# Transformer trunk layer on eight cores: pooling half first in the output projection, mixing ahead of attention, pooled copy on VectorE, more warm-up products

## The chip, the cores and the metric

The kernel runs on the 8 cores of one Trainium2 chip. Each core has TensorE (PE in the profile, with its weight loads as PEld), VectorE (DVE), ScalarE (ACT), GpSimd (POOL) and SyncE (SP), which here issues every DMA. Each engine works through its own list of instructions in the order in which the program gives them, and semaphores order the engines against each other. The metric is the time in device microseconds of the slowest core.

## What is computed

One layer of a streaming encoder on 1024 tokens of width 1024, in float32:

```python
h = rms_norm(x, norm1_g)
u, q, k, v = split(h @ w_in)                     # 512, 512, 128, 128 columns
a = pool_mixer(u)                                # trailing means of 2, 4, 8, 16 tokens minus identity,
                                                 # then a 128x128 map for each of 4 channel groups, times a scale
b = swa_sink_attention(q, k, v)                  # 8 query heads, 2 key heads, own chunk of 64 and the one before
x = x + concat([a, b]) @ w_out                   # 1024 -> 1024
h2 = rms_norm(x, norm2_g)
x = x + square(relu(h2 @ w_up)) @ w_down         # 1024 -> 4096 -> 1024
```

## The kernel before, in words

Each core takes 128 tokens (and the 64 before them as keys and halo) and reads all the weights. SyncE streams the weights in pieces, in the order of the list PIECES, into a ring of 8 buffers of 1 MB; a buffer is loaded again once TensorE has used its piece (the semaphore w_used). The four first loads, the leads, carry x and the weights of the queries.

Nearly every product is made in three passes (`passes`, lines 752 to 754): ScalarE rounds a piece to its high part (`high_part`, line 357, or `half_high`, line 364, for half of a piece), VectorE subtracts that from the piece for the low part (`low_part`, line 537, or `half_low`, line 543), and TensorE multiplies high by high, high by low and low by high. So each piece is worked on by DMA, ScalarE, VectorE and TensorE in turn. Each of the three engines has its order written out by hand, the lists at the end of its block, and an instruction whose input isn't there holds all that stand behind it.

The steps around the change, with their lines:

- TensorE starts with 8 products of a constant tile (`warm_up`, line 972), then the query projection in four parts, one for each lead (`project_q`, line 798), the sums of squares of x (line 980), and the projections of keys and values, of u (`project_u`) and of u's halo of 16 tokens (`project_u_halo`, lines 788 and 789, in four parts).
- Scores (lines 834 and 823) lead to the softmax on VectorE and ScalarE. `transpose_probs` (line 864) turns the probabilities, in two sets; ScalarE copies each out (`copy_pT`, line 443); `attend` (line 873) multiplies by the values. ScalarE takes the high part of the result (`b_high`, line 449) and VectorE the low part (`b_low`, line 657).
- `pool_own` (line 843) and `pool_halo` (line 850) make the pooled channels in one PSUM bank. `copy_pooled` (line 424, on ScalarE) copies them out, `mix` (line 857) maps each group, and `a_high` (line 430, ScalarE) and `a_low` (line 648, VectorE), with one instruction for each of four groups, split the result.
- `project_out(half, dh)` adds to one 512-column half dh of the output the product with one half of w_out's rows: half 0 for the pooling part a, half 1 for the attention part b. Its four pieces are numbered 12 to 15; the first two are split in halves (HALVED), and 14 and 15 whole. Before, the order is attention, pooling, attention, pooling, and the very first block does its eight passes with the high part of b first (lines 885 and 886) and the four with the low part last (line 889).
- After that x1 is added up (`add_x1`, line 663), transposed (line 909), split, and the MLP runs, 48 passes for each 512 hidden columns and a transpose (line 936).

Of the kernel before, what the change touches and what calls it, by code (L numbers as in the profile page):

```python
# [10 lines left out]
ACT = mybir.ActivationFunctionType  # L11
# [4 lines left out]
BANK = 512  # L16
# [5 lines left out]
GROUPS = len(WINDOWS)  # L22
# [6 lines left out]
KT = D // P  # L29
# [15 lines left out]
PIECES = [("Q", j, 0, 2 * BANK) for j in range(4)]  # L45
PIECES += [("K", j, 0, BANK) for j in range(4)]
PIECES += [("P", j, 0, 2 * BANK) for j in range(4)]
FRONT = len(PIECES)
PIECES += [("O", half, dh, 4 * BANK) for dh in range(2) for half in (1, 0)]
UP = lambda fb, kh: ("U", fb, kh, 4 * BANK)  # L50
DOWN = lambda fb: [("D", fb, j, 2 * D) for j in range(2)]
PIECES += [UP(0, 0), UP(1, 0), UP(0, 1), UP(1, 1), UP(2, 0), UP(2, 1)]
# [8 lines left out]

RAW, HIGH = 8, 6
AHEAD = 3
WARM = 8

LEADS = 4
X_WORDS = 2 * KEYS
WHOLE = {AT["Q", j, 0] for j in range(4)}
HALVED = {AT["O", 1, 0], AT["O", 0, 0]}

RING_START = 3
FRONT_SLOT = [None] * LEADS + [(0, j * BANK) for j in range(4)] + [(1 + j // 2, j % 2 * 2 * BANK) for j in range(4)]
# [32 lines left out]
def build_program():  # L105
# [8 lines left out]
    with ExitStack() as ctx:  # L114
# [235 lines left out]
        def _(sc):  # L350
# [8 lines left out]
            def half_high(i, h):  # L359
                landed(sc, i)  # L360
                if held_before(i, HIGH) is not None:
                    sc.wait_ge(w_used, held_before(i, HIGH) + 1)
                words = slice(h * 2 * BANK, (h + 1) * 2 * BANK)
                nc.scalar.activation(hi_of(i)[:, words], raw_of(i)[:, words], ACT.Copy).then_inc(half_hi[i], 1)
# [53 lines left out]
            def copy_u_halo():  # L418
                sc.wait_ge(w_used, done("P", 3, 0))
                nc.scalar.activation(u_halo, bank[UH_B], ACT.Copy, scale=rinv1[:, 2:3]).then_inc(u_copied, 1)  # L420

            def copy_pooled():
                sc.wait_ge(pooled_done, 1)
                nc.scalar.activation(pooled_T, bank[POOLED_B].rearrange("p (g n) -> p g n", g=GROUPS),
                                     ACT.Copy).then_inc(pooled_ready, 1)

            def a_high():
                sc.wait_ge(mix_done, 1)
                for g in range(GROUPS):
                    nc.scalar.activation(abT_hi[:, g, :], bank[MIX_B][:, g * P:(g + 1) * P], ACT.Copy,  # L430
                                         scale=cols[:, C_POOL + g:C_POOL + g + 1]).then_inc(a_hi, 1)

            def exponentials(s):
                sc.wait_ge(neg_max_ready, s + 1)
                for b in range(4):
                    nc.scalar.activation(scores[s][:, b, :], bank[SC_B[s]][:, b * P:(b + 1) * P], ACT.Exp,
                                         bias=neg_max[s][:, b:b + 1], accum_out=row_sum[s][:, b:b + 1]).then_inc(exp_done, 1)
                sc.wait_ge(gap_ready, s + 1)
                nc.scalar.activation(sink_exp[s], gap[s], ACT.Exp).then_inc(exp_done, 1)

            def copy_pT(s):
                sc.wait_ge(pT_done, s + 1)
                nc.scalar.activation(probs_T[s], bank[PT_B[s]], ACT.Copy).then_inc(pT_copied, 1)

            def b_high():
                sc.wait_ge(att_done, 1)
                src = bank[ATT_B].rearrange("p (c t i) -> p t c i", c=2, t=PAIRS)
                out = abT_hi[:, 4:8, :].rearrange("p t (c i) -> p t c i", c=2)
                nc.scalar.activation(out, src, ACT.Copy).then_inc(b_hi, 1)
# [51 lines left out]
            exponentials(0)  # L501
            copy_u_own()
            exponentials(1)
            half_high(12, 1)
            copy_pT(0)
            copy_u_halo()
            copy_pT(1)
            half_high(13, 0)
            copy_pooled()
            b_high()  # L510
            a_high()
            half_high(13, 1)
            high_part(14)
            high_part(15)
# [17 lines left out]
        def _(dve):  # L532
# [7 lines left out]
            def half_low(i, h):  # L540
                dve.wait_ge(half_hi[i], h + 1)
                words = slice(h * 2 * BANK, (h + 1) * 2 * BANK)
                nc.vector.tensor_tensor(out=lo_of(i)[:, words], in0=raw_of(i)[:, words],
                                        in1=hi_of(i)[:, words].bitcast(F32),
                                        op=ALU.subtract).then_inc(half_lo[i], 1)
# [86 lines left out]
            def softmax_tail(s):  # L632
# [6 lines left out]
                for b in (0, 2):  # L639
                    scale = inv_den[s][:, b:b + 2].rearrange("p (b a) -> p b a", a=1).to_broadcast([P, 2, P])  # L640
                    half = scores[s][:, b:b + 2, :]
                    nc.vector.tensor_tensor(out=half, in0=half, in1=scale, op=ALU.mult).then_inc(probs_ready, 1)

            def a_low():

                dve.wait_ge(a_hi, GROUPS)
                for g in range(GROUPS):
                    nc.vector.scalar_tensor_tensor(out=abT_lo[:, g, :], in0=bank[MIX_B][:, g * P:(g + 1) * P],
                                                   scalar=cols[:, C_POOL + g:C_POOL + g + 1],
                                                   in1=abT_hi[:, g, :].bitcast(F32),  # L650
                                                   op0=ALU.mult, op1=ALU.subtract).then_inc(a_lo, 1)

            def b_low():
                dve.wait_ge(b_hi, 1)
                split = lambda t: t[:, 4:8, :].rearrange("p t (c i) -> p t c i", c=2)
                src = bank[ATT_B].rearrange("p (c t i) -> p t c i", c=2, t=PAIRS)
                nc.vector.tensor_tensor(out=split(abT_lo), in0=src, in1=split(abT_hi).bitcast(F32),
                                        op=ALU.subtract).then_inc(b_lo, 1)

            def add_x1(h):  # L660
                dve.wait_ge(w_used, done("O", 0, h))
                dve.wait_ge(x_tok_in, 16)
                nc.vector.tensor_tensor(out=x1[:, half_cols(h)], in0=bank[X1_B[h]], in1=x_tok[:, half_cols(h)],
                                        op=ALU.add).then_inc(x1_ready, 1)
# [49 lines left out]
            half_low(12, 0)  # L714
            softmax_tail(1)
            half_low(12, 1)
            half_low(13, 0)
            b_low()
            a_low()
            half_low(13, 1)  # L720
            low_part(14)
            low_part(15)
# [23 lines left out]
        def _(pe):  # L746
# [55 lines left out]
            def transpose_k():  # L802
                pe.wait_ge(k_n_ready, 2)
                for c in range(2):
                    last = nc.tensor.transpose(bank[KT_B][:, c * P:(c + 1) * P], k_n[:, c, :], ident)
                last.then_inc(kT_done, 1)
# [70 lines left out]
            def project_out(half, dh, between={}):  # L877
                i = AT["O", half, dh]
                hi, lo = blocks(i, BANK)
                if (half, dh) == (1, 0):  # L880
                    pe.wait_ge(b_hi, 1)
                    for n in range(4):
                        if n % 2 == 0:
                            pe.wait_ge(half_lo[i], n // 2 + 1)
                        nc.tensor.matmul(bank[X1_B[dh]], abT_hi[:, 4 + n, :], hi[:, n, :], start=n == 0, stop=False)
                        nc.tensor.matmul(bank[X1_B[dh]], abT_hi[:, 4 + n, :], lo[:, n, :], start=False, stop=False)
                    pe.wait_ge(b_lo, 1)
                    for n in range(4):
                        last = nc.tensor.matmul(bank[X1_B[dh]], abT_lo[:, 4 + n, :], hi[:, n, :], start=False, stop=False)
                    last.then_inc(w_used, 1)  # L890
                    return
                if i not in HALVED:
                    weights_ready(i)
                pe.wait_ge(*((b_lo, 1) if half else (a_lo, GROUPS)))
                for n in range(4):
                    if n in between:
                        between[n]()
                    if i in HALVED and n % 2 == 0:
                        pe.wait_ge(half_lo[i], n // 2 + 1)
                    k = 4 * half + n  # L900
                    last = passes(bank[X1_B[dh]], abT_hi[:, k, :], abT_lo[:, k, :], hi[:, n, :], lo[:, n, :],
                                  k == KT // 2, k == KT // 2 - 1)
                last.then_inc(w_used, 1)

            def transpose_x1(h):
# [80 lines left out]
            pe.wait_ge(pool_set, 5)  # L986
            for j in range(4):
                project_q(j)
            sum_squares()
            for j in range(4):  # L990
                project_kv(j)
# [2 lines left out]
            transpose_q()  # L994
            project_u(1)
            transpose_k()
            project_u_halo(1)
            score_bias()
            score()
            project_u(2)  # L1000
            project_u(3)
            project_u_halo(2)
            transpose_probs(0)
            pool_own()
            project_u_halo(3)
            transpose_probs(1)
            pool_halo()
            attend()
            mix()
            project_out(1, 0)  # L1010
            project_out(0, 0)
            project_out(1, 1)
            project_out(0, 1, {0: lambda: transpose_x1(0)})
            up(FIRST_MLP, {2: lambda: transpose_x1(1)})
            up(FIRST_MLP + 1)
            for i in range(FIRST_MLP + 2, AT["L", 0, 0]):
# [83 lines left out]
```

## Time and profile before

| | |
|---|---|
| median of the runs | 152.37 us (152.25 to 152.43) |
| the profiled execution's own time | 152.4 us |
| its span on the slowest core (core 5) | 150.7 us, 1.7 us less than its time |
| spans of the eight cores | 149.1 to 150.7 us |
| PE busy | 140.6 us (93%) |
| DVE busy | 114.1 us (76%) |
| ACT busy | 108.5 us (72%) |
| moved by DMA | 45.46 MB, mean 302 GB/s |

A busy share is a mean over the whole span. What one stage costs is read from the timelines of its engines and from the waits in it: which instruction starts late, and what released it. Recorded instructions of one engine overlap a little at their ends, so the distance from one start to the next is often some 0.1 us less than the recorded duration; that distance is what an instruction costs its engine.

### The profile page before, as it was taken

How to read it: one execution, taken by the hardware profiler on the slowest of the kernel's cores; microseconds unless marked ns; L12 is line 12 of the kernel's file. 1: busy time of each engine (PE TensorE's matmuls, PEld its weight loads, DVE VectorE, ACT ScalarE, POOL GpSimd, SP SyncE). 2: the span in 40 equal slices, each digit the busy share in tenths (PEclk: the TensorE clock that was granted, in tenths of full speed). 3: DMA queues.
4: the chain of work that ended last, by engine and by line, in shares of the span. 5: the costliest groups of instructions: out<-in, count | busy, mean ns of one | idle time of the engine just before them, and what ended most of it. 6: DMA issues, size and time to landing. Idle time of an engine off the chain costs nothing.

```text
span 150.7 us, 2193 instructions; the slowest of 8 cores (149.1 to 150.7 us)
## 1 busy us (share of the span) xinstructions
PE 140.6 (93%) x668; PEld 109.4 (73%) x668; DVE 114.1 (76%) x116; ACT 108.5 (72%) x134; POOL 14.2 (9%) x29
## 2 busy tenths in 40 slices
PE   5479999999899899999999999999999999999992
PEld 1033499777676677888888888888888888888892
DVE  0047689458568979999989959959959777974971
ACT  3053697849979997969998697697689669666700
POOL 6000060782000000400000000000000000000000
PEclk9978999999999999999999999999999999999999
DMA  3999999999999999999999999999999999987003
GB/s 92 228 309 292 340 356 327 346 348 325 347 348 344 346 331 348 354 330 333 294 322 311 335 335 357 341 339 333 359 339 346 348 333 348 338 251 233 24 14 125
DMA packets 8218, 45.46 MB, mean 302 GB/s; under 512 B 912, under 2 KB 1168, under 8 KB 4112
## 3 DMA queue, kind: packets, MB, share of 16 engines
q1 hardware_dynamic: 8208, 45.34, 90.1%
q8 instruction: 5, 0.08, 0.2%
q14 instruction: 5, 0.04, 0.1%
HBM read 44.81 MB, written 0.52 MB: 301 GB/s over the span
## 4 chain that ended last, share of the span: by engine, by line
PE 78%; DMA 7%; DVE 6%; ACT 4%; issue 3%; SPq 1%; DVEq 0%; ACTq 0%
PE bank L752 23%; PE bank L754 23%; PE bank L753 22%; DMA lead_s<-lead 7%; PE bank L936 2%; DVE low L537 2%; ACT high L357 1%; DVE s_max L623 1%; PE bank L789 1%; PE bank L788 1%; PE bank L823 1%; DVE x_gain L551 1%; PE bank L843 1%; PE bank L857 1%; ACT x_hi L369 1%
## 5 line engine op out<-in xcount | busy, mean ns | idle before, releaser
L537 DVE TENSOR_TENSOR low<-raw,high 128x2048 fp32r<-128x2048 f32 (+2 forms) x46 | 84.5, 1870 | 11.7 <-ACT high L357 11.5
L357 ACT ACTIVATE high<-raw 128x2048 fp32r<-128x2048 f32 (+2 forms) x46 | 70.9, 1577 | 5.7 <-DMA raw<-w 5.5
L752 PE MATMUL bank<-high,x1T_hi 128*128 128x512 f32 x64 | 25.9, 405 | 0.1
L752 PE MATMUL bank<-high,hT_hi 128*128 128x512 f32 (+1 forms) x68 | 25.7, 378 | 0.0
L754 PE MATMUL bank<-high,hT_lo 128*128 128x512 f32 (+1 forms) x68 | 25.6, 377 | 0.0
L753 PE MATMUL bank<-low,hT_hi 128*128 128x512 f32 (+1 forms) x68 | 25.6, 376 | 0.0
L754 PE MATMUL bank<-high,x1T_lo 128*128 128x512 f32 x64 | 25.0, 391 | 0.0
L753 PE MATMUL bank<-low,x1T_hi 128*128 128x512 f32 x64 | 24.9, 389 | 0.0
L752 PEld LDWEIGHTS bank<-high,hT_hi 128*128 128x128 f32 x68 | 12.8, 188 | 2.3
L753 PEld LDWEIGHTS bank<-low,hT_hi 128*128 128x128 f32 x68 | 12.8, 188 | 2.3
L754 PEld LDWEIGHTS bank<-high,hT_lo 128*128 128x128 f32 x68 | 12.8, 188 | 2.4
L752 PEld LDWEIGHTS bank<-high,x1T_hi 128*128 128x128 f32 x64 | 12.0, 188 | 3.1 <-issue 0.9
L754 PEld LDWEIGHTS bank<-high,x1T_lo 128*128 128x128 f32 x64 | 12.0, 188 | 2.7
L753 PEld LDWEIGHTS bank<-low,x1T_hi 128*128 128x128 f32 x64 | 12.1, 188 | 2.2
L798 PE MATMUL bank<-lead_s,x_gain 128*128 128x512 f32 x16 | 8.9, 718 | 3.3 <-DVE x_gain L551 3.3
L466 ACT ACTIVATE relu<-bank,rinv 128x512 f32<-128x512 f32 x8 | 5.5, 688 | 6.1 <-PE bank L754 6.1
L798 PEld LDWEIGHTS bank<-lead_s,x_gain 128*128 128x128 f32 x16 | 3.4, 223 | 8.9 <-issue 8.9
L476 ACT ACTIVATE hT_hi<-bank 128x512 fp32r<-128x512 f32 x8 | 4.7, 593 | 5.2 <-PE bank L936 5.2
L752 PE MATMUL bank<-high,x_hi 128*128 128x256 f32 (+1 forms) x24 | 8.0, 334 | 0.2 <-issue 0.2
L374 ACT ACTIVATE x_sq<-lead_s 128x384 f32<-128x384 f32 x4 | 2.1, 523 | 7.9 <-DMA lead_s<-lead 7.9
L753 PE MATMUL bank<-low,x_hi 128*128 128x256 f32 (+1 forms) x24 | 7.6, 319 | 0.0
L754 PE MATMUL bank<-high,x_lo 128*128 128x256 f32 (+1 forms) x24 | 7.6, 318 | 0.0
(117 smaller groups left out, 161.3 us busy)
## 6 DMA issues: line engine op xcount, KB each, us to landing
raw<-w SPq DMA_DIRECT2D x32, 1024.0 KB, 11.4
raw<-w SPq DMA_DIRECT2D x12, 512.0 KB, 9.9
lead_s<-lead SPq DMA_DIRECT2D x3, 704.0 KB, 10.6
raw<-w SPq DMA_DIRECT2D x4, 256.0 KB, 13.6
lead_s<-lead SPq DMA_DIRECT2D x1, 721.0 KB, 6.6
x_tok<-x SPq DMA_DIRECT2D x1, 512.0 KB, 26.4
tables_s<-tables SPq DMA_DIRECT2D x1, 480.0 KB, 16.6
y<-x SPq DMA_DIRECT2D x1, 256.0 KB, 2.1
```

The costliest lines, as they stand in the source:

```text
L357: nc.scalar.activation(hi_of(i), raw_of(i), ACT.Copy).then_inc(w_hi, 1)
L369: nc.scalar.activation(x_hi[:, ks, :], x_gain[:, ks, :], ACT.Copy).then_inc(x_hi_ready, 1)
L374: nc.scalar.activation(x_sq[:, ks, :], xT[j], ACT.Square).then_inc(x_sq_ready, 1)
L466: nc.scalar.activation(relu[fb % 2], bank[Z_B[fb % 3]], ACT.Relu, scale=rinv2).then_inc(relu_ready, 1)
L476: nc.scalar.activation(hT_hi[fb % 3], bank[HT_B[fb % 3]].rearrange("p (f n) -> p f n", f=4), ACT.Copy).then_inc(hT_hi_ready, 1)
L537: nc.vector.tensor_tensor(out=lo_of(i), in0=raw_of(i), in1=hi_of(i).bitcast(F32), op=ALU.subtract).then_inc(w_lo, 1)
L551: nc.vector.tensor_tensor(out=x_gain[:, ks, :], in0=xT[j], in1=gain, op=ALU.mult).then_inc(x_gained, 1)
L752: nc.tensor.matmul(out, a_hi, b_hi, start=first, stop=False)
L753: nc.tensor.matmul(out, a_hi, b_lo, start=False, stop=False)
L754: return nc.tensor.matmul(out, a_lo, b_hi, start=False, stop=last)
L798: last = nc.tensor.matmul(bank[Q_B], x_gain[:, k, own], raw_of(i)[:, half_cols(n)], start=k == 0, stop=k == KT - 1)
L936: last = nc.tensor.transpose(bank[HT_B[fb % 3]][:, f * P:(f + 1) * P], hid[fb % 2][:, f * P:(f + 1) * P], ident)
```

## The change

The output projection takes the pooling half first in both column halves, and so pieces 12 to 15 are loaded in the order pooling, attention, pooling, attention. The special first block is gone; each block with pooling rows waits for the low part of one group at a time. On TensorE, all of u's halo and `pool_own` come before the first `transpose_probs`, and `mix` before `attend`; `score_bias` moves ahead of the halo's second part. On ScalarE, the halo copy comes right after the exponentials, `a_high` and `b_high` come before both halves of piece 13, and `copy_pooled` is gone. It is on VectorE now, behind the second half of piece 12. The warm-up has 11 products in place of 8, and two more follow each of the first two parts of the query projection.

```diff
-PIECES += [("O", half, dh, 4 * BANK) for dh in range(2) for half in (1, 0)]
+PIECES += [("O", half, dh, 4 * BANK) for dh in range(2) for half in (0, 1)]
...
-WARM = 8
+WARM = 11
+FILL = (2, 2, 0, 0)
...
             exponentials(1)                      # ScalarE
+            copy_u_halo()
+            copy_pT(0)
             half_high(12, 1)
-            copy_pT(0)
-            copy_u_halo()
             copy_pT(1)
+            a_high()
+            b_high()
             half_high(13, 0)
-            copy_pooled()
-            b_high()
-            a_high()
             half_high(13, 1)
...
+            def copy_pooled():                   # VectorE
+                dve.wait_ge(pooled_done, 1)
+                nc.vector.tensor_copy(out=pooled_T, in_=bank[POOLED_B].rearrange("p (g n) -> p g n", g=GROUPS)
+                                      ).then_inc(pooled_ready, 1)
...
             def add_x1(h):
-                dve.wait_ge(w_used, done("O", 0, h))
+                dve.wait_ge(w_used, done("O", 1, h))
...
             half_low(12, 1)
+            copy_pooled()
+            a_low()
+            b_low()
             half_low(13, 0)
-            b_low()
-            a_low()
             half_low(13, 1)
...
             def project_out(half, dh, between={}):
-                if (half, dh) == (1, 0):
...
-                pe.wait_ge(*((b_lo, 1) if half else (a_lo, GROUPS)))
+                if half:
+                    pe.wait_ge(b_lo, 1)
                 for n in range(4):
...
+                    if not half:
+                        pe.wait_ge(a_lo, n + 1)
...
             for j in range(4):                   # TensorE
                 project_q(j)
+                warm_up(FILL[j])
...
             transpose_k()
+            score_bias()
             project_u_halo(1)
-            score_bias()
             score()
             project_u(2)
             project_u(3)
             project_u_halo(2)
+            project_u_halo(3)
+            pool_own()
             transpose_probs(0)
-            pool_own()
-            project_u_halo(3)
+            pool_halo()
             transpose_probs(1)
-            pool_halo()
+            mix()
             attend()
-            mix()
+            project_out(0, 0)
             project_out(1, 0)
-            project_out(0, 0)
-            project_out(1, 1)
-            project_out(0, 1, {0: lambda: transpose_x1(0)})
+            project_out(0, 1)
+            project_out(1, 1, {0: lambda: transpose_x1(0)})
```

## Rows read from the trace of the kernel before

**Rows 1.** Windows, core 5: PE, PEld, DVE, ACT, POOL busy; granted clock; DMA share; GB/s.
```profile
80.00:100.00 20.00, 20.00 (x93) 16.53 (x92) 16.76 (x10) 16.11 (x13) 0.00 (x0) 1.00 1.00 341
```
**Rows 2.** Waits of ACT after 40 us: total, times, longest.
```profile
ACT high L357 <- DMA raw<-w: 3.4, 4, 1.4
```
**Rows 3.** Waits of PE: total, times, longest.
```profile
PE bank L752 <- DVE low L537: 0.9, 1, 0.9
```
**Rows 4.** Chain that ended last, 44 to 50 us: start, us, what.
```profile
45.18 1.81 ACT high L357
47.08 2.30 DVE low L537
...
49.63 0.47 PE bank L752
```
**Rows 5.** Timeline of PE, 35 to 43 us: start, us, what [idle before].
```profile
35.41 0.39 PE L789 MATMUL bank<-low,x_halo 128*128 128x512 f32 x1
...
36.75 1.13 PE L843 MATMUL bank<-band,u_own 128*128 128x128 f32 x8
...
38.42 0.39 PE L789 MATMUL bank<-low,x_halo 128*128 128x512 f32 x1
38.65 0.60 PE L864 MATMUL bank<-ident,scores 128*128 128x128 f32 x4
39.85 1.04 PE L850 MATMUL bank<-tables_s,u_halo 128*128 128x16 f32 x8 [0.60 <-ACT u_halo L420]
40.82 1.08 PE L873 MATMUL bank<-probs_T,values 128*64 128x256 f32 x8
41.83 1.16 PE L857 MATMUL bank<-pooled_T,tables_s 128*128 128x128 f32 x8
```
**Rows 6.** Timeline of ACT, 37 to 46 us.
```profile
37.05 1.07 ACT L364 ACTIVATE high<-raw 128x1024 fp32r<-128x1024 f32 x1
37.99 0.61 ACT L443 ACTIVATE probs_T<-bank 128x512 f32<-128x512 f32 x1
...
39.98 1.06 ACT L364 ACTIVATE high<-raw 128x1024 fp32r<-128x1024 f32 x1
40.98 0.60 ACT L424 ACTIVATE pooled_T<-bank 128x512 f32<-128x512 f32 x1
42.01 0.60 ACT L449 ACTIVATE abT_hi<-bank 128x512 fp32r<-128x512 f32 x1 [0.43 <-PE bank L873]
43.09 1.14 ACT L430 ACTIVATE abT_hi<-bank,lead_s 128x128 fp32r<-128x128 f32 x4 [0.48 <-PE bank L857]
44.10 1.08 ACT L364 ACTIVATE high<-raw 128x1024 fp32r<-128x1024 f32 x1
45.05 9.13 ACT L357 ACTIVATE high<-raw 128x2048 fp32r<-128x2048 f32 x5
```
**Rows 7.** Timeline of DVE: a half piece's low part, the pooling low parts, x1.
```profile
41.13 1.23 DVE L543 TENSOR_TENSOR low<-raw,high 128x1024 fp32r<-128x1024 f32 x1 [1.42 <-ACT high L364]
...
44.34 1.13 DVE L648 SCALAR_TENSOR_TENSOR abT_lo<-bank,lead_s,abT_hi 128x128 fp32r<-128x128 f32 x4 [0.94 <-ACT abT_hi L430]
...
51.49 0.69 DVE L663 TENSOR_TENSOR x<-bank,x_tok 128x512 f32<-128x512 f32 x1
```
**Rows 8.** Timeline of PE before 22 us: warm-up, queries, squares, keys' third part.
```profile
1.73 3.57 PE L972 MATMUL bank<-load 128*128 128x512 bf16 x8 [1.73 <-POOL load L308]
8.57 8.91 PE L798 MATMUL bank<-lead_s,x_gain 128*128 128x512 f32 x16 [3.27 <-DVE x_gain L551]
17.74 0.79 PE L980 MATMUL bank<-ones,x_sq 128*128 128x1 f32 x8 [0.26 <-DVE x_sq L562]
...
21.74 0.35 PE L752 MATMUL bank<-high,x_hi 128*128 128x256 f32 x1 [0.16 <-issue]
```
**Rows 9.** Windows of core 5, columns as in rows 1: where the granted clock changes.
```profile
9.00:10.00 1.00, 1.00 (x3) 0.40 (x2) 0.56 (x1) 0.04 (x1) 0.00 (x0) 0.54 0.91 332
...
12.00:13.00 1.00, 1.00 (x3) 0.27 (x2) 0.84 (x2) 0.40 (x1) 0.00 (x0) 0.75 1.01 313
```

More of the change, by code:

```diff
@@ L68 @@
 WHOLE = {AT["Q", j, 0] for j in range(4)}
-HALVED = {AT["O", 1, 0], AT["O", 0, 0]}
+HALVED = {AT["O", 0, 0], AT["O", 1, 0]}
 RING_START = 3
@@ L420, in copy_u_halo @@
                 nc.scalar.activation(u_halo, bank[UH_B], ACT.Copy, scale=rinv1[:, 2:3]).then_inc(u_copied, 1)
[L422 to L425, printed above, removed]
             def a_high():
@@ L879, in project_out @@
                 hi, lo = blocks(i, BANK)
-                if (half, dh) == (1, 0):
[L881 to L891, printed above, removed]
                 if i not in HALVED:
                     weights_ready(i)
-                pe.wait_ge(*((b_lo, 1) if half else (a_lo, GROUPS)))
+                if half:
+                    pe.wait_ge(b_lo, 1)
                 for n in range(4):
@@ L899, in project_out @@
                         pe.wait_ge(half_lo[i], n // 2 + 1)
+                    if not half:
+                        pe.wait_ge(a_lo, n + 1)
                     k = 4 * half + n
                     last = passes(bank[X1_B[dh]], abT_hi[:, k, :], abT_lo[:, k, :], hi[:, n, :], lo[:, n, :],
-                                  k == KT // 2, k == KT // 2 - 1)
+                                  k == 0, k == KT - 1)
                 last.then_inc(w_used, 1)
```

## The prediction, made before the changed kernel ran

> **What bounds the kernel now.** I began with the windows of the slowest core's long middle part: from 80 to 100 us PE is busy in all 20.00 us, while DVE has 16.76 and ACT 16.11 [rows 1]. From the first block of the MLP to its end PE has no gap; so whatever PE loses or wins ahead of 56 us goes into the end one for one. The DMA engines are as full in that part, share 1.00 at 341 GB/s, and ACT waits four times for a piece to land, 3.4 us in all [rows 2]. PE never waits for that, as these pieces are split some three ahead; but it says that a PE that runs much earlier would meet the DMA, while one that runs later only gains room.
>
> Next come the waits of PE. After the start there is one of size, 0.9 us at the third block of the output projection, for a low part of VectorE [rows 3]. The chain of work that ended last shows where that comes from: ScalarE's high part of piece 14 from 45.18, 1.81 us, then VectorE's low part from 47.08, 2.30 us, and the product at 49.63 [rows 4]. So the output projection isn't bound by its own products: its third block starts when ScalarE has worked through its list as far as piece 14. That list is what the change reorders, and the reader should look at ScalarE's timeline [rows 6] more than at PE's.
>
> On ScalarE, 37.05 to 45.05 us holds: a half piece, a copy of probabilities, the halo copy, another copy, a half piece at 39.98, the pooled copy at 40.98, b_high at 42.01, a_high at 43.09, a half piece at 44.10, and piece 14 at 45.05 [rows 6]. Its waits in there are short: the two with a price are 0.43 and 0.48 us [rows 6]. It has a half piece (39.98) to do just while PE makes the pooled product.
>
> **The change, part by part.** *The order of column halves and pieces* costs nothing by itself: the same 48 products of w_out at 0.23 us each, as many splits, and loads of the same size in the same places of SP's queue. SP reuses a buffer after a piece's last use, so later use of piece 12 means a later issue of the load behind it; the waits in [rows 2] have PE's lateness to spend on that, so I put it at 0.
>
> *The chain up to the mixing*, worked through on core 5:
>
> 1. PE ends the halo's third part at 35.41 + 0.39 = 35.80 [rows 5]. The fourth follows at once: 4 products; the last of the fourth part starts 0.23 ahead of the next group (38.42, 38.65) [rows 5], so 4 x 0.23 = 0.92, to 36.72. `pool_own` takes 1.13, to 37.85. The first set of probabilities, whose inputs are ready by then, takes what the second does now: 38.65 + 0.60 less the end of the halo product at 38.42 + 0.39, so 0.44 [rows 5], to 38.29.
> 2. ScalarE has done the halo copy by then and waits. It sees PE's end some 0.1 us later, as at 43.09 against 41.83 + 1.16 = 42.99 [rows 5, 6]. It copies from 38.39; such a copy costs it some 0.5 to 0.6 (0.61 recorded, and starts overlap by about 0.1, as 37.05 + 1.07 against 37.99 shows) [rows 6], so 0.51. Then the second half of piece 12 runs from 38.90 for 1.07, to 39.97. It ended at 38.12 before.
> 3. VectorE's queue has the low part of that half **ahead of the pooled copy**. It starts 0.09 after its high part (41.13 against 39.98 + 1.06) [rows 6, 7], at 40.06, for 1.23: 41.29. The pooled product on PE has long been done: the halo's part of it follows the transposes at 38.29 and takes 1.04 [rows 5], 39.33. So the copy, which could start at 39.4, starts at 41.3. No row shows this copy on VectorE. The nearest is its 128x512 pass that reads a PSUM bank with a second operand, 0.69 [rows 7]; ScalarE's own copy took 0.60 [rows 6]. I take 0.69, to 41.98.
> 4. PE starts 0.25 after VectorE (49.63 against 47.08 + 2.30) [rows 4], at 42.23; `mix` takes 1.16 [rows 5], to 43.39. Behind that wait on PE stand `attend` and all of the output projection. From the transposes' end near 39.8 PE is idle for some 2.4 us.
>
> *From the mixing to piece 14.* a_high starts at 43.49, 0.4 later than now (43.09) [rows 6]. That alone is little; what counts is what ScalarE has behind it. Now it is one half piece, then piece 14. After the change b_high stands there too (0.60 recorded, some 0.5 from start to start; its input is ready at about 43.39 + 1.08 [rows 5], just as a_high ends) and the other half of piece 13, 0.95 from start to start (44.10 to 45.05) [rows 6]. The pooled copy, 0.60, is gone from the list, but the time it leaves is spent waiting for `mix`. So piece 14 starts at 45.05 + 0.4 + 0.5 + 0.95 = 46.9, **1.85 us later**. VectorE is free by then: a_low, b_low and the two halves of piece 13 (1.13, 0.69, 1.23, 1.23 [rows 7]) end some 0.1 before that high part does. The third block starts at 49.63 + 1.85 = 51.5.
>
> *PE's own path* is only a little shorter. The first block waits for a_low's first group: a_high ends at 43.49 + 1.14 = 44.63, VectorE starts 0.11 later (44.34 against 43.09 + 1.14), takes 1.13 / 4 = 0.28 [rows 6, 7], and with 0.25 for PE that is 45.3. Two blocks of 12 products at 0.23 end at 50.8; PE would be 1.2 later than 49.63 even if piece 14 were there. The 0.9 us wait of [rows 3] shrinks to some 0.7, and does not leave. These two ends bound the stage from below at +1.2; above I allow 0.5 for a copy and a `mix` that run slower from idle, +2.35. I take +1.8, as the chain of ScalarE has a row for each step. All behind the third block, x1's sum, its transposes, piece 15, 16 and on, hangs on the same engines in the same order and moves with it; none of it has a gap that could take this up.
>
> *Warm-up and fillers.* Eight products took 3.57 us, so 0.45 each [rows 8]; three more end at 6.64, before the first query product at 8.57. They are hidden. The four fillers cost 4 x 0.23 at full clock or twice that at half. On core 5 the query products run for 8.91 us with no wait after the first [rows 8], for the granted clock fell to 0.5 (1.2 of 2.4 GHz) from about 9.1 to 12.5 [rows 9], right after PE had idled 3.27 us [rows 8]. What follows is held by VectorE's sums anyway (0.26), and a later step waits 0.16 [rows 8], so 0.4 is cover. Longer warm-up leaves an idle stretch of 1.9 in place of 3.27 us, which should make the fall rarer, and each half-clock stretch like that costs half of 3.4 us, 1.7. So the fillers are worth between 0 and 4 x 0.45 - 0.4 = +1.4 us, and a better clock gives at most 0.1 or 0.2, as the squares then wait for VectorE. I take 0.
>
> The move of `score_bias` swaps two groups that both run ahead of the scores: 0.
>
> **Sum.** 152.4 (the profiled execution's own time: span 150.7 and 1.7 around it; the median is 152.37) + 1.8 = **154.2 us**, slower by 1.2%.
>
> **The rivals.**
>
> *The clock falls in the new gap (155.6).* PE's new idle stretch before `mix` is about 2.4 us, with 0.9 more behind `attend`; no such gap stands in the middle now. At the start a gap of 3.27 us preceded a fall that lasted some 3.4 us [rows 8, 9]. Half of that, 1.7, is lost work, less about 0.5 that hides in the wait for piece 14: 1.2 to 1.7 more, 155.4 to 155.9. For it: gap and fall stand together on this core. Against it: the new gap is shorter, with work on both sides. [...] Chance 0.16.
>
> *The fillers push (155.2).* On a slow core at half clock through the first two query parts, about 1.0 of their 1.8 us comes through. Chance 0.10.
>
> *The mixing isn't held (152.4), no difference.* ScalarE and VectorE follow the new lists, but the second half of piece 12 is out of VectorE's way before the pooled product. Then the copy starts at 39.4 in place of 41.3, and all after it is 1.9 earlier: piece 14 at 45.0. Against: step 2, where that half waits behind a copy that waits for a later transpose. Chance 0.06.
>
> *Faster (151.9).* ScalarE is spared the pooled copy; with no new wait, piece 14 starts 0.6 earlier, and the third block too. That decides only if the copy on VectorE starts before 39.4: each us after that moves piece 14 by one. For it speaks that the fourth halo part comes 2 us earlier; against it that the pooled product itself ends at 39.33. Chance 0.06.
>
> **How the numbers follow.** Forecast 0.62, from 153.5 (+1.2) to 154.8; clock 0.16; fillers 0.10; same 0.06; faster 0.06. A measurement can tell some 0.2% (0.3 us) from no change. Slower 0.62 + 0.16 + 0.10 = 0.88, same 0.06, faster 0.06. The range leaves out the last two, and goes to 155.7 for most of the clock's and fillers' cases: 153.3 to 155.7.
>
> **What would show it.** In the changed profile: ScalarE idle for some 0.7 us before the first copy of probabilities and for over 2 before a_high; VectorE's second half of piece 12 near 40.1, right before the pooled copy; PE idle over 2 us before `mix`; the third block's start near 51.5; granted clock 1.00 from 39 to 50 us. I am wrong if a_high starts no later than 42, or if piece 14's high part starts by 45.3; and wrong in the rest if PE shows gaps in the MLP.

## The result, and the profile after

The changed kernel is slower: 1.0195 times the kernel before, with a 95% interval of 1.0159 to 1.0231, or about 155.4 us against 152.4. The forecast was 154.2, with a range of 153.3 to 155.7. Some executions here ran the MLP at a granted clock of 0.81 on one die or both; the ratios leave them out, and one kernel below had no others.

The page of the changed kernel, part 2, in 40 slices of 3.9 us: PE's busy tenths, the granted clock, and the DMA.

```profile
PE   5779999999499899999999999999999999999992
PEclk9999999999857999999999999999999999999999
DMA  3999999999999799999999999999999999856003
```

There is one new hole in PE, a 4 in the eleventh slice (some 39 to 43 us), and right behind it a dip of the granted clock. The MLP is as full as before. The cores of that execution:

```profile
core 0: 150.4 us, clock 1.000
core 1: 154.6 us, clock 0.976
...
core 3: 152.3 us, clock 0.978
...
core 6: 152.6 us, clock 0.977
```

Core 0 is the only one of eight whose clock never fell after 20 us. It shows the order alone; core 1, the slowest, shows what comes on top. First core 0: ScalarE (timeline, start, duration, what, idle before), where [rows 6] showed the kernel before.

```profile
35.35 0.70 ACT L421 ACTIVATE u_halo<-bank,rinv 128x512 f32<-128x512 f32 x1
36.44 0.60 ACT L439 ACTIVATE probs_T<-bank 128x512 f32<-128x512 f32 x1 [0.38 <-PE bank L865]
36.93 1.05 ACT L365 ACTIVATE high<-raw 128x1024 fp32r<-128x1024 f32 x1
37.92 0.60 ACT L439 ACTIVATE probs_T<-bank 128x512 f32<-128x512 f32 x1
41.28 1.14 ACT L426 ACTIVATE abT_hi<-bank,lead_s 128x128 fp32r<-128x128 f32 x4 [2.76 <-PE bank L858]
42.30 0.61 ACT L445 ACTIVATE abT_hi<-bank 128x512 fp32r<-128x512 f32 x1
42.80 2.01 ACT L365 ACTIVATE high<-raw 128x1024 fp32r<-128x1024 f32 x2
44.70 3.72 ACT L358 ACTIVATE high<-raw 128x2048 fp32r<-128x2048 f32 x2
```

VectorE on the same core, where [rows 7] stood:

```profile
38.08 1.23 DVE L538 TENSOR_TENSOR low<-raw,high 128x1024 fp32r<-128x1024 f32 x1 [1.00 <-ACT high L365]
39.22 0.68 DVE L641 COPY pooled_T<-bank 128x512 f32<-128x512 f32 x1
42.54 1.12 DVE L648 SCALAR_TENSOR_TENSOR abT_lo<-bank,lead_s,abT_hi 128x128 fp32r<-128x128 f32 x4 [2.63 <-ACT abT_hi L426]
```

And PE, where [rows 5] and the wait of [rows 3] stood:

```profile
34.85 1.05 PE L844 MATMUL bank<-band,u_own 128*128 128x128 f32 x8
35.74 0.60 PE L865 MATMUL bank<-ident,scores 128*128 128x128 f32 x4
36.30 1.04 PE L851 MATMUL bank<-tables_s,u_halo 128*128 128x16 f32 x8
37.19 0.64 PE L865 MATMUL bank<-ident,scores 128*128 128x128 f32 x4
40.05 1.13 PE L858 MATMUL bank<-pooled_T,tables_s 128*128 128x128 f32 x8 [2.23 <-DVE pooled_T L641]
...
43.03 0.47 PE L753 MATMUL bank<-high,abT_hi 128*128 128x512 f32 x1 [0.84 <-DVE abT_lo L648]
...
49.42 0.47 PE L753 MATMUL bank<-high,abT_hi 128*128 128x512 f32 x1 [0.64 <-DVE low L532]
```

The reader is to see one chain in the three: the pooled product ends at 37.34, but VectorE starts the copy at 39.22, behind the second half of piece 12, which ScalarE had ready at 37.98. PE idles 2.23 us, ScalarE 2.76 ahead of a_high. Behind a_high stand b_high and two half pieces, and piece 14 starts 3.42 us after a_high. On core 0 of the kernel before the same two starts are 1.96 apart:

```profile
42.70 1.14 ACT L430 ACTIVATE abT_hi<-bank,lead_s 128x128 fp32r<-128x128 f32 x4 [0.48 <-PE bank L857]
...
44.66 1.93 ACT L357 ACTIVATE high<-raw 128x2048 fp32r<-128x2048 f32 x1
```

As the leads land up to 2 us earlier or later from core to core, I compare stages from the start of the scores' products (line 823 or 824) on the same core. Core 0 of each, in us:

| kernel | scores start | mix after it | third block after it | first transpose of x1 after it | last product after it |
|---|---|---|---|---|---|
| before | 30.16 | 11.29 | 19.08 | 21.91 | 117.38 |
| changed | 29.09 | 10.96 | 20.33 | 23.17 | 118.49 |
| changed, copy first | 29.94 | 9.19 | 18.55 | 21.40 | 117.42 |
| changed, gap filled | 29.94 | 10.96 | 20.16 | 23.01 | 118.49 |
| before, copy on VectorE | 30.04 | 11.31 | 18.53 | 21.38 | 117.84 |
| mended | 29.97 | 9.19 | 18.28 | 21.15 | 117.00 |

So without a fall of the clock the order costs 20.33 - 19.08 = 1.25 us at the third block, and 1.1 at the end.

On core 1 the granted clock falls right in the gap. Windows of 2 us; columns as in [rows 1]:

```profile
40.00:42.00 2.00, 0.31 (x3) 0.07 (x1) 1.43 (x2) 1.01 (x2) 0.00 (x0) 0.87 1.01 352
42.00:44.00 2.00, 1.46 (x7) 1.49 (x8) 0.40 (x1) 0.00 (x0) 0.00 (x0) 0.50 0.94 336
...
46.00:48.00 2.00, 2.00 (x8) 1.30 (x5) 1.76 (x5) 1.40 (x2) 0.00 (x0) 0.50 1.01 348
48.00:50.00 2.00, 2.00 (x10) 1.60 (x9) 1.75 (x2) 2.00 (x3) 0.00 (x0) 0.92 0.93 311
```

The engine was idle for 2.23 us, and from that gap on it had half its clock (1.2 of 2.4 GHz) for some 6.8 us. In them mix takes 2.05 us and the attention 1.98, against 1.13 and 1.08 on core 0:

```profile
42.55 2.05 PE L858 MATMUL bank<-pooled_T,tables_s 128*128 128x128 f32 x8 [2.23 <-DVE pooled_T L641]
44.52 1.98 PE L874 MATMUL bank<-probs_T,values 128*64 128x256 f32 x8
```

Its last product ends 120.28 us after its scores start, 1.8 later than core 0's 118.49. In this one execution core 1 also began late: its sums of squares start at 19.29, where the latest of the kernel before is 17.88.

### The profile page after: what moved, and what is told of

It is laid out like the page before. It is cut to its first block, busy times and chain, and to the rows that moved or that the text cites. A ratio compares the mean times of both kernels' runs of the same rounds, so it can differ in the third digit from the quotient of the medians.

```text
span 154.6 us, 2212 instructions; the slowest of 8 cores (150.4 to 154.6 us)
## 1 busy us (share of the span) xinstructions
PE 145.0 (94%) x675; PEld 112.9 (73%) x675; DVE 114.4 (74%) x117; ACT 107.3 (69%) x133; POOL 14.2 (9%) x29
## 4 chain that ended last, share of the span: by engine, by line
PE 85%; DMA 4%; DVE 3%; ACT 3%; issue 3%; ACTq 0%; DVEq 0%
PE bank L753 23%; PE bank L755 23%; PE bank L754 22%; PE bank L799 6%; DMA lead_s<-lead 4%; PE bank L928 2%; DVE low L532 1%; ACT high L365 1%; PE bank L858 1%; PE bank L874 1%; PE bank L790 1%; ACT high L358 1%; PE bank L789 1%; PE bank L964 1%; PE bank L824 1%
## 5 line engine op out<-in xcount | busy, mean ns | idle before, releaser
L532 DVE TENSOR_TENSOR low<-raw,high 128x2048 fp32r<-128x2048 f32 (+2 forms) x46 | 84.0, 1868 | 12.1 <-ACT high L358 12.1
L754 PEld LDWEIGHTS bank<-low,x1T_hi 128*128 128x128 f32 x64 | 12.1, 188 | 2.2
L799 PE MATMUL bank<-lead_s,x_gain 128*128 128x512 f32 x16 | 9.7, 750 | 2.3 <-DVE x_gain L546 2.3
L964 PE MATMUL bank<-load 128*128 128x512 bf16 x15 | 6.5, 597 | 1.7 <-POOL load L309 1.7
```

The source lines that it names most:

```text
L532: nc.vector.tensor_tensor(out=lo_of(i), in0=raw_of(i), in1=hi_of(i).bitcast(F32), op=ALU.subtract).then_inc(w_lo, 1)
L754: nc.tensor.matmul(out, a_hi, b_lo, start=False, stop=False)
L799: last = nc.tensor.matmul(bank[Q_B], x_gain[:, k, own], raw_of(i)[:, half_cols(n)], start=k == 0, stop=k == KT - 1)
L964: nc.tensor.matmul(bank[KT_B], load[:, 0:P], load, start=True, stop=True)
```

## Experiments

Two theories stood ahead. Mine: VectorE's copy waits behind a half piece, this delays mix, ScalarE has more behind a_high, and the hole in PE brings the clock down on top. The rivals: ScalarE's new order alone is the loss; the fall is hidden by the wait for piece 14; or the fillers at the start are the loss.

**The pooled copy ahead of the half piece.**

```diff
             softmax_tail(1)
+            copy_pooled()
             half_low(12, 1)
-            copy_pooled()
             a_low()
```

> The changed kernel with one edit: on VectorE the pooled copy stands ahead of the second half of piece 12. Theory (the copy is held by that half, and the hole it tears into TensorE's stream costs the rest): the copy starts some 0.1 us after the pooled product, mix about 1.8 us earlier against the scores, TensorE's idle stretch ahead of mix falls from 2.23 to some 0.4 us, the granted clock stays at 1.00 from 38 us on, and the third block of the output projection comes 2.0 us earlier than in the changed kernel's core without a fall (18.4 us after the scores' products start, against 20.3): 151.7 to 152.8 us in all, what is left of the loss being the start. Rival (ScalarE's new list, with b_high and the other half of piece 13 behind a_high, is the bound wherever the copy stands): third block at 19.5 or later, 153.5 us or more.

0.9973 times the kernel before, 0.9949 to 0.9996: this one move takes back the whole loss and a little more. Core 0, VectorE and then PE:

```profile
38.29 0.69 DVE L641 COPY pooled_T<-bank 128x512 f32<-128x512 f32 x1 [0.50 <-PE bank L851]
38.93 1.23 DVE L538 TENSOR_TENSOR low<-raw,high 128x1024 fp32r<-128x1024 f32 x1
```

```profile
39.13 1.13 PE L858 MATMUL bank<-pooled_T,tables_s 128*128 128x128 f32 x8 [0.46 <-DVE pooled_T L641]
...
48.49 0.47 PE L753 MATMUL bank<-high,abT_hi 128*128 128x512 f32 x1 [0.63 <-DVE low L532]
```

The idle stretch is 0.46 us, no core's clock falls in mid-kernel, and the third block comes 18.55 us after the scores, as expected (18.4). The rival's 19.5 is out: ScalarE's order costs nothing that the earlier mix doesn't repay. The little more is less sure than the loss taken back. The third block is 0.3 to 0.6 us earlier than before on all eight cores of this execution, but only cores 4, 5 and 6 keep that to their last product, 116.7 us after the scores; core 0 ends at 117.42 against 117.38 before, and core 1, whose ScalarE waits 12.1 us for pieces to land after 55 us, at 118.51. The mended version below shows the same.

**The gap filled.** Nine products of the constant tile between the transposes and `mix`, in bank 6, which is free then:

```diff
+            def keep_busy(n):
...
+                for _n in range(n):
+                    nc.tensor.matmul(bank[SC_B[1]], load[:, 0:P], load, start=True, stop=True)
...
             transpose_probs(1)
+            keep_busy(9)
             mix()
```

> The changed kernel with nine products of the constant tile (into a bank that is free then) between the second set of probabilities and mix, so that TensorE has no idle stretch there while everything waits as before. Theory (the clock's fall is a second cost beside the wait): granted clock 1.00 on all cores from 20 us on, mix at the same time as before, third block 20.3 us after the start of the scores, and 153.0 to 154.2 us, some 1 to 1.5 us less than the changed kernel. Rival (the fall hides in the wait for piece 14's low part): clock 1.00 and still 155.0 us or more.

1.0075 times, 1.0047 to 1.0104. PE of core 0, and its clock in the window after (columns as above):

```profile
38.72 1.89 PE L969 MATMUL bank<-load 128*128 128x512 bf16 x8
40.90 1.13 PE L858 MATMUL bank<-pooled_T,tables_s 128*128 128x128 f32 x8 [0.29 <-DVE pooled_T L641]
```

```profile
42.00:44.00 2.00, 1.17 (x10) 0.59 (x10) 0.62 (x3) 1.87 (x6) 0.00 (x0) 1.00 0.95 328
```

`mix` starts 10.96 us after the scores, just as in the changed kernel; only the engine's idle time is gone, and with it the fall, on all eight cores. So the wait, with the rest of the new order, costs 0.75%, 1.1 us; the fall, which went when the idle time was filled, is the rest.

**The changed kernel again.**

> The changed kernel once more, as it is, beside the others on the same chip. Theory: TensorE idle 2.2 us ahead of mix on every core, the granted clock down to 0.5 right after on most, 1.016 to 1.022 times the kernel before, 154.8 to 155.9 us. Rival (the fall belonged to that one execution): 1.005 to 1.010 times, as with the filled gap.

1.0198 times, 1.0147 to 1.0248. All cores idle 2.23 us ahead of mix, and on five of eight the clock falls then (the three others, 2, 3 and 7, go on at full clock). Core 4, columns as above:

```profile
38.00:40.00 2.00, 0.01 (x1) 0.00 (x0) 1.73 (x2) 0.70 (x2) 0.00 (x0) 0.92 1.02 348
40.00:42.00 2.00, 1.75 (x8) 1.78 (x8) 0.10 (x1) 0.00 (x0) 0.00 (x0) 0.50 0.94 336
```

Against the filled gap the fall is worth 1.0198 - 1.0075 = 1.2%, 1.9 us, though the two intervals leave that a width of some 0.6% to each side. The two ran on different chips, each ratio being against the kernel before on its own; the next run, on the chip of the filled gap, keeps the gap and gives 1.0162 - 1.0075 = 0.9%, 1.3 us. In the traces, cores whose fall lasts 6.8 us end 120.3 us after their scores and cores without a fall 118.5, 1.8 apart.

**The start.** First the changed kernel with 8 warm-up products and no fillers:

```diff
-WARM = 11
-FILL = (2, 2, 0, 0)
+WARM = 8
+FILL = (0, 0, 0, 0)
```

> The changed kernel with 8 warm-up products and no fillers, as before. Theory (the fillers cost on a core that starts at half clock, and the rest is the order): the sums of squares no later than 17.9 us on any core against 19.29 on the slowest one, mix still 10.9 us after the scores with the fall behind it, 154.2 to 155.2 us, some 0.5 us less than the changed kernel. Rival (the start is hidden): the same as the changed kernel, 155.3 us, within 0.2.

1.0162 times, 1.0130 to 1.0193. The sums of squares start at 18.11 on the latest core, not at 17.9 as expected. As this interval and that of the changed kernel overlap, it doesn't tell 0.5 us from nothing. The other way round, the kernel before with the new start alone:

> The kernel before with 11 warm-up products and the fillers, nothing else. Theory: 152.4 to 153.3 us; where a slow core is at half clock during the first two query parts its sums of squares come up to 1.4 us late, where not nothing changes. Rival (hidden): 152.4 us, within 0.2.

1.0005 times, 0.9986 to 1.0025: nothing, as the rival had it. Where a core does start at half clock the fillers show, as on core 5 of this execution, whose first two take 1.06 us:

```profile
8.59 2.95 PE L799 MATMUL bank<-lead_s,x_gain 128*128 128x512 f32 x4 [2.23 <-DVE x_gain L552]
11.33 1.06 PE L973 MATMUL bank<-load 128*128 128x512 bf16 x2
```

Its squares start at 18.09, and its span is 150.5 us, within 0.2 of the longest of the eight.

**ScalarE's half piece ahead of a_high**, VectorE as in the changed kernel:

```diff
             copy_pT(1)
+            half_high(13, 0)
             a_high()
             b_high()
-            half_high(13, 0)
             half_high(13, 1)
```

> The changed kernel with one edit: on ScalarE the first half of piece 13 stands ahead of a_high, in the time in which it waits for mix; VectorE's pooled copy stays where it is. Theory: the idle stretch of 2.2 us ahead of mix and the clock's fall stay, piece 14 comes 0.95 us earlier, of which TensorE can use the 0.6 us for which its third block waited; 154.2 to 155.1 us. Rival (the order on ScalarE alone was the loss): third block 1 us earlier than in the changed kernel, no fall, 153.0 us or less.

It has no total that can be compared, so only what lies ahead of 50 us is read, and the expected time stays untested. On core 6, with full clock until 48.9, piece 14's high part starts at 44.80, 14.66 us after the scores (30.14); that is the 0.95 earlier than core 0 of the changed kernel (15.61). But the third block comes 20.04 after them, only 0.3 earlier, since VectorE now works from a_low to piece 14's low part without a pause. The 2.23 us ahead of mix stay, and the clock falls on five of the eight cores, so the rival, a third block 1 us earlier and no fall, is out. So the half piece's 0.95 is real on ScalarE, and most of it was covered by VectorE's list.

**The copy on VectorE in the kernel before**, with the second half of piece 13 in ScalarE's freed place:

```diff
             half_high(13, 0)             # ScalarE
-            copy_pooled()
+            half_high(13, 1)
             b_high()
             a_high()
-            half_high(13, 1)
...
             half_low(12, 1)              # VectorE
+            copy_pooled()
             half_low(13, 0)
```

> The kernel before with the pooled copy on VectorE (behind the second half of piece 12, where its queue is empty in that kernel) and on ScalarE the second half of piece 13 in the copy's old place, ahead of b_high; attention half first as before. Theory (ScalarE's list up to piece 14 sets the third block, so 0.95 us taken off what stands behind a_high is worth that much until TensorE's own path ends): piece 14's high part 0.95 us earlier, the 0.90 us wait of the third block gone or below 0.15, 151.3 to 151.9 us. Rival (VectorE is the bound once it has the copy): wait still 0.5 or more, 152.1 us or more.

0.9976 times, 0.9949 to 1.0003. The third block is 0.55 us earlier on core 0 (18.53 against 19.08), its wait 0.34 in place of 0.90 (below 0.15 was expected), and 152.0 us by the ratio where 151.3 to 151.9 was expected. At the end of core 0 nothing is left of the 0.55 (117.84 against 117.38); over the eight cores the last product comes from 116.5 to 118.6 us after the scores.

**All mended.** The changed kernel with the copy first, the start undone, and ScalarE's list ordered so that it has work while it waits:

```diff
             copy_u_halo()
-            copy_pT(0)
             half_high(12, 1)
+            copy_pT(0)
             copy_pT(1)
+            half_high(13, 0)
             a_high()
             b_high()
-            half_high(13, 0)
             half_high(13, 1)
```

> The changed kernel with the pooled copy ahead of the second half of piece 12 on VectorE, and on ScalarE that half ahead of the first copy of probabilities and the first half of piece 13 ahead of a_high, so that ScalarE has work wherever it waited; start as before (8 products, no fillers). Theory (what is left behind a_high on ScalarE sets the third block until TensorE's own two blocks do): piece 14's high part a further 1 us earlier than with the copy moved alone, third block 18.1 us after the scores in place of 18.55, where TensorE's own path ends; 151.3 to 152.0 us. Rival (ScalarE isn't what is late there): third block stays at 18.5, 152.2 us.

The third block comes at 18.28, close to the 18.1 expected and 0.8 ahead of the kernel before. Yet the time is 1.0013 times, 0.9986 to 1.0041: no gain. From the first transpose of x1 to the last product, core 1 took 95.54 us before and takes 97.02 now, the most of the eight; cores 4, 5 and 7 lose nothing (95.2 to 95.3). ScalarE's waits after 55 us for a piece to land, core 1 of the kernel before, then of the mended one:

```profile
ACT high L357 <- DMA raw<-w: 5.7, 5, 1.5
```

```profile
ACT high L358 <- DMA raw<-w: 11.0, 11, 1.6
```

By these waits PE meets the DMA. To test that, both orders with 3 MB less to load. Of six weight pieces of the MLP the kernel leaves out the second half, so their products are not the reference's:

```diff
+LIGHT = {AT["U", fb, kh] for fb in (3, 4, 5) for kh in range(2)}
...
+                part = slice(0, width(i) // 2 if i in LIGHT else width(i))
-                sp.dma_start(raw_of(i), src).then_inc(w_in[slot_of(i, RAW)[0]], 16)
+                sp.dma_start(raw_of(i)[:, part], src[:, part]).then_inc(w_in[slot_of(i, RAW)[0]], 16)
```

> The mended order with 3 MB less to load: of six weight pieces of the MLP (hidden blocks 3 to 5 of w_up) only the first half is loaded; ScalarE reads that half twice and VectorE writes a low part of zeros, with instructions of the same sizes, so the products of those pieces are not the reference's and every engine but the DMA has the same work. Theory (the mended order gains 0.8 us by the transposes of x1 and loses it again in the MLP to weights that land late): from the first transpose of x1 to the last product 95.5 us on every core, as in the kernel before, ScalarE's waits for landings nearly gone, 151.3 to 152.0 us, 0.5% less than the kernel before. Rival (the loss in the MLP has another cause, VectorE or ScalarE running behind): as with the mended order, 152.5 us or more.

0.9913 times, 0.9889 to 0.9936. Core 1 takes 95.13 us from the transpose to the last product, the other seven 95.13 to 95.16, and core 1's ScalarE waits:

```profile
ACT high L365 <- DMA raw<-w: 2.4, 3, 0.9
```

> The kernel before with the same 3 MB less to load and the same products left wrong in the six pieces. Theory (TensorE is late enough there that landings don't reach it): no change, 152.4 us, within 0.2%. Rival (the DMA sets the end of the kernel before too): 152.0 us or less.

0.9980 times, 0.9961 to 0.9998. So the same relief gives the mended order 1.0% (from 1.0013 on another chip) and the kernel before 0.2%, and on the chip of these two runs the mended order is 0.7% ahead: landings cost the kernel before little, and on the slowest cores take all that the mended order had gained. Apart from these two runs, two versions lie some 0.25% under the kernel before, the copy moved first (0.9973) and the copy on VectorE alone (0.9976, whose interval just takes in 1); both beat the changed kernel by about 2%.

## Why the prediction was right, and where it was wrong

*What bounds the stage*: right. The third block of the output projection ends ScalarE's chain, PE is full from there on, and what it loses is lost at the end.

*The chain up to the mixing*: the mechanism held, and its size was off. The copy follows the half piece, the pooled product has been done for 1.9 us, PE idles 2.23 us where 2.4 was said; ScalarE waits 0.38 us ahead of the first copy of probabilities, not 0.7. a_high was put 0.4 us later than before; on core 0 it comes 12.19 us after the scores against 12.54, so 0.35 earlier. Three of its terms show: `pool_own`, taken at 1.13 us, costs 0.89 from start to start in the running stream (34.85 to 35.74); the half piece's low part and the copy with PE's start behind it, taken at 1.23 and 0.94, cost 1.14 and 0.83; and core 5, on which the sum was made, had its third block 18.83 us after the scores before, while core 0 had it at 19.08. A sum made on the slowest core took over that core's luck. The prediction's own signs of being wrong, a_high by 42 us or piece 14's high part by 45.3, are met as they stand on core 0 (41.28 and 44.70), as its scores start at 29.09. They were set on core 5, whose scores start at 30.80; counted from there they are 11.2 and 14.5, and core 0 has 12.19 and 15.61, so the delay of the chain holds.

*From a_high to piece 14*: right in size. b_high and a half piece behind a_high were to add 0.5 + 0.95, and add 3.42 - 1.96 = 1.46. So the order costs 1.1 to 1.25 us where 1.8 was predicted; the filled gap gives the same, 1.1.

*The clock*: this is the step that failed. "Granted clock 1.00 from 39 to 50 us" was to be seen, and the fall had a chance of 0.16. It came on seven of eight cores in the first execution and five of eight in the next; the time is that of the slowest core, so one in eight would have sufficed. The rival's mechanism and its place hold, and its 155.6 is nearer to the result than the forecast. Its price (1.2 to 1.7 us on top; 1.3 to 1.9 measured) holds in part by luck: it took a fall of 3.4 us with 0.5 hidden, while the falls that cost 1.8 lasted 6.8 us, so that 1.6 of the 3.4 lost were hidden. That the result lies in the stated range is owed to the part added for this rival and the fillers: the forecast's own part ends at 154.8, and an order that cost less than forecast (1.1 in place of 1.8) met a fall that the sum left out. What spoke against it, a shorter gap with work on both sides, was no protection. The Trainium skill, in TensorE: Matmul & The Clock Gate (Why this matters for your kernels), warns against idle gaps of TensorE in mid-kernel that are longer than this one. These traces differ from it, and they decide: the clock fell after 2.23 us of idle time on 12 of 16 cores.

*The start*: taken at 0, and 0.05% with 0.2% to either side when alone. Where the first two fillers run at half speed (1.06 us against 0.59 for the next two) the squares come late, from 18.09 on core 5 above to 19.29 on core 1 of the changed kernel. Three of six traced executions with fillers have a core at 19.07 or later; without them the latest core starts at 17.88 to 18.68. So the rival's push is real on such a core, but not in every execution. Whether they matter in the changed kernel stays open within some 0.5 us.

*The faster rival* had the right point, the moment from which the copy starts, and its size at the third block: with the copy first, it comes 0.53 us earlier than before (0.6 was its price). That the time, too, is 0.27% less (0.3%) is partly luck, as only three of eight cores kept the gain to the end in the execution with a trace. Gains there end at what the prediction's first paragraph names, that a PE which runs earlier meets the DMA; the two runs with less to load show it.

## What to carry to other kernels

When a step moves to another engine, what counts is not its duration but the instruction that it stands behind there; one line further up its queue was worth about 2% here. A hole in TensorE's stream is to be priced twice, once as a wait and once as a clock that may fall after it, and with several cores the worst of them sets the time. Before a stage is made faster, look at what the next stage lives on: here the gain of 0.8 us ran into the landing of weights.

## What the runs showed of the hardware that was not expected

An idle stretch of 2.23 us in the middle of dense work was followed by half clock on 12 of 16 cores (changed kernel, two executions), for 2.4 to 3.4 us on nine and 6.8 us on three of them, and on 11 of 16 in the two variants that keep the gap. In the kernel before and the seven variants whose gaps there are some 0.9 us or shorter, no core's clock fell after 20 us in the execution with a trace. Cores with the same gap to a hundredth of a us went either way. How that choice falls was not tried.
